# GpSimd forms the low part of each weight unit in two half-width instructions instead of one

### What does this kernel compute?

```python
proj = u @ w_in                                              # HGRN2: 1024 x 4096
qkv = (u @ w_qkv).reshape(B, S, 3, ATTN_HEADS, ATTN_HEAD_DIM)
gate, up = jnp.split(u @ w_in, 2, axis=-1)                   # SwiGLU: 1024 x 5632
return (jax.nn.silu(gate) * up) @ w_down
```

### What does the change do?

`lo` issues two instructions, one on the left and one on the right half of the unit's columns (512 and 512 of 1024; 704 and 704 of 1408). Only the second counts up `w_lo`. Nothing else is different.

```diff
                 w = WIDTH[section]
                 pool.wait_ge(s["w_hi"], done)
-                nc.gpsimd.tensor_tensor(ws[:, 1, slot, 0:w], ring[:, r, 0:w], ws[:, 0, slot, 0:w].bitcast(F32),
-                                        ALU.subtract).then_inc(s["w_lo"], 1)
+                for part in (slice(0, w // 2), slice(w // 2, w)):
+                    m = nc.gpsimd.tensor_tensor(ws[:, 1, slot, part], ring[:, r, part], ws[:, 0, slot, part].bitcast(F32),
+                                                ALU.subtract)
+                m.then_inc(s["w_lo"], 1)
```

### What does the profiler show before the change?

How to read it: one execution, slowest core, us unless ns; L and a number is a source line. 1 busy time by engine, 2 the same in 40 slices (tenths; PEclk the granted TensorE clock), 3 DMA queues, 4 the chain that set the end, 5 groups by cost and what they waited for, 6 DMA issues and landing times. The chain is left out here.

```text
span 2156.9 us, 28006 instructions
## 1 busy us (share of the span) xinstructions
PE 2118.8 (98%) x10234; PEld 1746.9 (81%) x10234; DVE 1001.9 (46%) x1555; ACT 864.9 (40%) x1245; POOL 1153.6 (53%) x643
## 2 busy tenths in 40 slices
PE   7999999999999999999999999999999999999997
PEld 6888878888888988888888888888667888888886
DVE  7666584403442057745422436563783344422433
ACT  7777643312233234434222334453763233322322
POOL 5877655545554465455554555482224555554552
PEclk9999999999999999999999999999999999999999
DMA  6222133323332322133332332322102223332331
GB/s 214 69 68 68 55 92 97 108 88 91 96 108 85 89 88 69 58 104 98 97 112 83 98 106 89 121 70 89 69 21 79 98 91 94 97 108 88 97 110 66
DMA packets 52966, 195.63 MB, mean 91 GB/s; under 512 B 6784, under 2 KB 7568, under 8 KB 52496
## 3 DMA queue, kind: packets, MB, share of 16 engines
q1 hardware_dynamic: 50688, 185.18, 27.8%
q10 hardware_dynamic: 2192, 9.29, 1.1%
HBM read 190.25 MB, written 4.19 MB: 90 GB/s over the span
## 5 line engine op out<-in xcount | busy, mean ns | idle before, releaser
L1697 POOL TENSOR_TENSOR w_split<-ring,w_split 128x1024 fp32r<-128x1024 f32 (+3 forms) x327 | 842.5, 2577 | 822.3 <-ACT w_split L1177 822.2
L1177 ACT CAST w_split<-ring 128x1024 fp32r<-128x1024 f32 (+3 forms) x327 | 356.3, 1090 | 1005.1 <-PE ps L476 874.3
L474 PE MATMUL ps<-u_split,w_split 128*128 128x512 f32 x1768 | 704.8, 399 | 10.9 <-DVE u_split L1924 10.7
L476 PE MATMUL ps<-u_split,w_split 128*128 128x512 f32 x1768 | 690.5, 391 | 0.0
L475 PE MATMUL ps<-u_split,w_split 128*128 128x512 f32 x1768 | 690.3, 390 | 0.0
L474 PEld LDWEIGHTS ps<-u_split,w_split 128*128 128x128 f32 x1768 | 333.1, 188 | 87.8 <-issue 17.5
L476 PEld LDWEIGHTS ps<-u_split,w_split 128*128 128x128 f32 x1768 | 332.9, 188 | 70.8
L475 PEld LDWEIGHTS ps<-u_split,w_split 128*128 128x128 f32 x1768 | 333.4, 189 | 69.2 <-issue 3.1
L474 PE MATMUL ps<-hid,w_split 128*128 128x512 f32 x648 | 253.8, 392 | 4.2 <-DVE arena L2258 2.8
L476 PE MATMUL ps<-hid,w_split 128*128 128x512 f32 x648 | 252.9, 390 | 0.0
L475 PE MATMUL ps<-hid,w_split 128*128 128x512 f32 x648 | 252.9, 390 | 0.0
(11 more groups left out here) (343 smaller groups left out, 2481.7 us busy)
## 6 DMA issues: line engine op xcount, KB each, us to landing
ring<-in_w_hgrn SPq DMA_DIRECT2D x32, 512.0 KB, 3.5
ring<-in_w_attn_qk SPq DMA_DIRECT2D x24, 512.0 KB, 3.5
ring<-in_w_merge SPq DMA_DIRECT2D x24, 512.0 KB, 3.7
ring<-in_w_gu0a SPq DMA_DIRECT2D x22, 512.0 KB, 3.5
ring<-in_w_gu0b SPq DMA_DIRECT2D x22, 512.0 KB, 3.5
ring<-in_w_gu1a SPq DMA_DIRECT2D x22, 512.0 KB, 3.6
ring<-in_w_gu1b SPq DMA_DIRECT2D x22, 512.0 KB, 3.5
ring<-in_w_gu2a SPq DMA_DIRECT2D x22, 512.0 KB, 3.5
```

Source lines behind the costliest of these rows:

```text
L474: nc.tensor.matmul(ps[:, bank], ws[:, 0, r, w], act[:, 0, c], start=c == 0, stop=False)
L476: m = nc.tensor.matmul(ps[:, bank], ws[:, 1, r, w], act[:, 0, c], start=False, stop=c == n - 1)
L1177: nc.scalar.copy(ws[:, 0, slot, 0:w], ring[:, r, 0:w]).then_inc(s["w_hi"], 1)
L1697: nc.gpsimd.tensor_tensor(ws[:, 1, slot, 0:w], ring[:, r, 0:w], ws[:, 0, slot, 0:w].bitcast(F32), ALU.subtract).then_inc(s["w_lo"], 1)
```

### How long did it take before?

| | |
|---|---|
| time of the profiled execution | 2158.66 us |
| its span, first to last instruction | 2156.9 us |
| mean granted TensorE clock | 0.995 |
| TensorE matmuls busy | 2118.8 us (98%) |
| GpSimd busy | 1153.6 us (53%), 643 instructions |
| of it line 1697 (`lo`) | 842.5 us, 327 instructions |
| VectorE busy | 1001.9 us (46%) |
| ScalarE busy | 864.9 us (40%) |

### What was predicted before the run?

TensorE, with matmuls filling 98% of the span, was taken as the bound, so only its waits count. Place-by-place terms sum to +3.6 us on 2158.3, giving 2161.9 us; range 2158.0 to 2165.8.

### Faster or slower?

About level: a run takes 0.32% more time than it did.

The changed kernel takes 2164.66 us (median of 8 runs, 2161.35 to 2166.70), the kernel before 2157.96 (8 runs beside them): ratio 1.0032, 95% interval 1.0023 to 1.0041, so 6.7 us slower. The profiled execution of the changed kernel took 2162.70 us, 4.0 more than that of before. The time lies inside the predicted range, but the class called likeliest (within 0.2%) was missed, and the 3.1 us between the forecast's +3.6 and the measured +6.7 have to be explained.

The account below looks back on a forecast made before the run.

Parts of the forecast that it names:

- no-difference rival: VectorE doesn't get in between the halves; only 0.15 us added at nine places, 2159.6 us; chance 0.15.
- faster rival: VectorE is let in and GpSimd loses nothing, so TensorE's waits behind VectorE shrink: 2154.8 us; chance 0.08.
- a disturbed and an undisturbed pair: Two halves with VectorE in between end 0.61 us later than the single `lo`, without it 0.15 us later.
- unit 3: Attention output: line 2320 comes between the halves, the second half ends later and TensorE waits for it: +1.1 us.
- units 16 and 24: Loop over HGRN heads: no spare time and no VectorE instruction inside, 2 x 0.15 = +0.3 us.
- the merge: End of the merge: line 2656 gets in after the first half, so TensorE starts sooner: -0.65 us.
- `nsa_tm`: Unit 1 of this section: a small delay from the halved low part, +0.1 us.
- starved rival: A run of VectorE instructions holds off a second half for 3.3 us at one place: 2165.2 us; chance 0.20.
- Down products: `lo` ends 0.61 us later against 0.52 spare: +0.1 us in each of six half blocks, +0.6.
- second SwiGLU block: Its first unit: line 1918 comes during `lo`, +0.61 us against 0.29 spare: +0.3 us.
- First HGRN head: GpSimd's own products start sooner, into VectorE's exponents, so the last exponent ends later: +0.8 us, bounds -1.75 to +1.2.
- Line 783: Attention heads: its wait for line 2326 stands behind two `lo` each 0.15 us later: +0.3 us twice, +0.6.

Follow-up runs that it names:

- e5: Against the changed kernel: halves only for about 250 of 327 units, those TensorE waited for kept in one instruction; median 2157.39 us, ratio 1.0000.
- e12: Against the kernel before: halves for four units alone (`hgrn` 4 of the first head, `hgrn_out` 0 and 1, `gu1a` 0); one execution, 2158.13 us.
- e11: The changed kernel run once more with nothing altered, for a profile of a slow execution; 2167.16 us.
- e9: Against the changed kernel: only `nsa_tm` in quarters and unit 1 of the merge's output product in a quarter and three quarters; median 2156.58 us, ratio 0.9997.
- e7: Against the changed kernel: every low part in four instructions of a quarter of the width instead of two; median 2173.64 us, ratio 1.0076.

### Why was the prediction right in its range and wrong in its class?

**What held.** VectorE does slip in between the halves (no-difference rival out), the second half does pay (faster rival out), and the sizes of a disturbed and an undisturbed pair are those forecast: unit 3's step 1.1, units 16 and 24 0.15 each, the merge -0.7, the units with spare time nearly nothing (0.4 us for 250 of them in e5). No half stood on the path longer than by one turn of VectorE except in `nsa_tm`, which was starved before too (4.73 us for 560 columns after, 5.93 for 1120 in the earlier trace rows) and steps only by 0.1. So a half of over 3 us, the sign that the prediction gave for the starved rival, is there, and yet the rival is wrong: that its 2165.2 lies near the measured time is luck.

**Down products and second SwiGLU block: the spare time was measured to the wrong instruction.** The halved unit ends 0.59 us later in both (3.81 us from start to end against 3.22, 3.00 against 2.41), as forecast (0.61). But I took the spare time up to the first matmul. Weight loads ahead of it, before and after:

```profile
428.27 0.19 PEld L474 LDWEIGHTS ps<-hid,w_split 128*128 128x128 f32 x1
...
428.50 0.19 PEld L475 LDWEIGHTS ps<-hid,w_split 128*128 128x128 f32 x1
```

```profile
428.73 0.19 PEld L474 LDWEIGHTS ps<-hid,w_split 128*128 128x128 f32 x1 [0.34 <-POOL w_split L1698]
...
428.83 0.19 PEld L475 LDWEIGHTS ps<-hid,w_split 128*128 128x128 f32 x1
```

The weight load of the first chunk waits for `w_lo`, and in the unbroken stream of before it runs during the matmul ahead, 0.23 us in front of its own. The spare time in the earlier trace rows was 0.29 and not 0.52. The load is 0.59 - 0.29 = 0.30 us late, and the stream behind it 0.23, not 0.1.

In the earlier trace rows nothing at all was to spare. There the wait for `w_lo` is an instruction of its own ahead of the load (line 469), with a further wait behind it. The view of this line before, then after, and the timeline after:

```profile
L469 PEldq EVENT_SEMAPHORE  x1: 51/51/51, 977.7 to 977.7; - x1
```

```profile
L469 PEldq EVENT_SEMAPHORE  x1: 51/51/51, 980.8 to 980.8; - x1
```

```profile
979.01 1.74 POOL L1698 TENSOR_TENSOR w_split<-ring,w_split 128x512 fp32r<-128x512 f32 x1
...
981.03 0.47 PE L474 MATMUL ps<-u_split,w_split 128*128 128x512 f32 x1 [0.37 <-POOL w_split L1698]
```

It comes right behind the end of `lo` in both traces (977.62 before, 980.75 after) and 0.03 us behind the semaphore, so it waited before the change too, and the 0.59 us go into the step whole (0.6, forecast 0.3).

The two terms are 1.1 us short by it, of which the next point cancels 0.8 by luck.

**First HGRN head: +0.8 became 0.** I counted the turns of VectorE with one halved unit, and for one the count was too high: e12 shows 0.5. That GpSimd waits 0.94 us for ScalarE in front of `hgrn` 5, which it did not before, may be why; this is not shown. The other halved unit, `hgrn` 5, gives 0.4 back (e12 against after).

**Not forecast: 0.75 us.** Line 574 (+0.25): no unit stands directly before it. Two pairs 0.15 longer each (`hgrn_out` 0 and 1, shown by e12) push GpSimd's next product; in the trace VectorE's line 2196 stands in that product, and ScalarE and TensorE follow. The rest is line 1092 and units whose spare time I had put above 0.1 us. Line 783, forecast twice, steps at a third head too, +0.27.

**Not forecast: the clock.** The steps explain 4.7 us and the profiled execution of after. The median is 6.7 above, because four of the eight executions fall into the upper group, to which e11 with its further stretches at 1.2 GHz belongs; it lies between the two groups, where no execution lies (the lower four alone are some 5 us above before). The clock was no term and no rival of the prediction, though the trace of before had it fall at 273.7, behind the 2.79 us wait in the earlier trace rows. Whether the change's longer waits bring the further stretches about is not shown, and why the clock falls in one execution and not in the next stays open.

### What carries over to other kernels?

Halving an instruction on a helper engine shortens the wait of whoever comes during it and lengthens the helper's own result by that turn: do it only where the result of the visitor, not of the helper, is what the bound engine waits for (here one place in 327). Measure spare time to the first instruction that carries the wait, a weight load or a wait ahead of it, not to the first matmul. With a bound engine that is 98% busy, give its clock a term of its own in the range (here 1.1 to 1.6 us for each 3.4 us at half clock), and time several executions.

### What did the runs show that I had not expected?

**The same run of VectorE can starve GpSimd or take turns with it.** The same run of VectorE's exponents held off GpSimd for whole (5.93 us), half and quarter units alike. After, then e9:

```profile
1398.85 4.73 POOL L1698 TENSOR_TENSOR w_split<-ring,w_split 128x560 fp32r<-128x560 f32 x1 [2.51 <-ACT w_split L1177]
...
1398.90 0.41 DVE L2053 TENSOR_TENSOR arena<-arena 128x256 f32<-128x256 f32 x1
```

```profile
1393.35 4.11 POOL L1699 TENSOR_TENSOR w_split<-ring,w_split 128x280 fp32r<-128x280 f32 x1 [1.85 <-ACT w_split L1177]
...
1393.39 0.41 DVE L2054 TENSOR_TENSOR arena<-arena 128x256 f32<-128x256 f32 x1
```

In both GpSimd starts 0.04 to 0.05 us ahead of the next VectorE instruction, and VectorE's run goes through undisturbed, 0.41 us each. In e7, GpSimd came 0.18 us ahead of the next one in the same run and the two alternated, about 1.0 us each. The distance alone doesn't decide: at 919.13 above GpSimd is 0.05 us ahead, and VectorE waits. The Trainium skill ("SBUF — State Buffer", "Who interferes with whom") has the shared port as a lock held for one instruction. The alternation in e7 agrees with that; the 4.1 to 5.9 us here do not, and the cause was not tried further.

**Parts below a half gained nothing at the merge.** In e9 VectorE came in after a quarter, but line 1890 (1887 before) began right behind the weight unit's last part: GpSimd's own work had become the limit, and TensorE's wait stayed at 0.68 us.
